# Eleven of thirteen projection tiles moved into the forgetting attention, and expert picks from 80 candidates with float16 look-ups

**Profile.** How to read it: one execution, slowest core, us unless ns; L and a number is a source line. 1 busy time by engine, 2 the same in 40 slices (tenths; PEclk the granted TensorE clock), 3 DMA queues, 4 the chain that set the end, 5 groups by cost and what they waited for, 6 DMA issues and landing times. The chain is left out here.

```text
span 3569.1 us, 48965 instructions
## 1 busy us (share of the span) xinstructions
PE 3132.2 (88%) x16720; PEld 1743.7 (49%) x16720; DVE 2368.9 (66%) x3962; ACT 1201.6 (34%) x1603; POOL 1709.4 (48%) x1016
## 2 busy tenths in 40 slices
PE   8699899779797999998999888867989998989997
PEld 3344677664344565555555555433434443434443
DVE  0420344556214889997999888558777877778878
ACT  1111111252113333333666665223333332333232
POOL 0311000002001354454566666668888878888783
PEclk9799555799898999999999999988999999999999
DMA  9223110222223355545799898988888878788785
GB/s 368 76 78 79 35 37 24 56 86 71 88 93 125 114 188 162 174 160 168 269 331 327 318 322 319 323 285 280 267 270 262 270 261 272 255 267 278 254 278 196
DMA packets 345486, 721.55 MB, mean 202 GB/s; under 512 B 31056, under 2 KB 177872, under 8 KB 339088
## 3 DMA queue, kind: packets, MB, share of 16 engines
q1 hardware_dynamic: 265840, 431.38, 35.2%
q0 software_dynamic: 79520, 288.53, 25.1%
HBM read 588.62 MB, written 131.20 MB: 202 GB/s over the span
## 5 line engine op out<-in xcount | busy, mean ns | idle before, releaser
L1284 PE MATMUL x_s<-h_hi,xu_hi 128*128 128x384 f16 x2048 | 679.1, 332 | 58.9 <-issue 31.6
L1285 PE MATMUL x_s<-h_lo,xu_hi 128*128 128x384 f16 x2048 | 678.7, 331 | 0.0
L1286 PE MATMUL x_s<-h_hi,xu_lo 128*128 128x384 f16 x2048 | 678.4, 331 | 0.0
L1877 PE MATMUL xo<-xv_hi,xa_hi 128*128 128x512 f16 x1536 | 472.4, 390 | 138.9 <-DVE xa_lo L1904 128.8
L1911 DVE SCALAR_TENSOR_TENSOR y_ffn<-gv_row,g_coef,y_ffn 128x1024 f32<-128x1024 f32 x256 | 455.7, 1780 | 204.5 <-DMA gv_row<-in_w_v,gv_idx 196.8
L1467 POOL TENSOR_TENSOR xu_lo<-xu_scaled,xu_hi 128x1024 f16<-128x1024 f32 x128 | 310.7, 2428 | 438.1 <-ACT xu_scaled L1381 437.7
L1545 DVE CUSTOM_DVE_ANT_0 g_junk<-g_row,h_rows 128x1024 f32<-128x1024 f32 x256 | 381.4, 1506 | 141.1 <-DMA g_row<-in_w_u,g_idx 138.3
L1877 PE MATMUL xo<-xv_lo,xa_hi 128*128 128x512 f16 x1536 | 469.1, 388 | 0.0
L1877 PE MATMUL xo<-xv_hi,xa_lo 128*128 128x512 f16 x1536 | 468.9, 388 | 0.0
L1495 POOL DMA_INDIRECT g_row<-in_w_u,g_idx x256 | 327.5, 1279 | 105.8 <-issue 50.1
L1823 POOL DMA_INDIRECT gv_row<-in_w_v,gv_idx x256 | 339.0, 1324 | 58.6 <-issue 51.7
(11 more groups left out here) (232 smaller groups left out, 4731.4 us busy)
## 6 DMA issues: line engine op xcount, KB each, us to landing
xu_raw<-in_w_u_turned SPq DMA_DIRECT2D x128, 512.0 KB, 5.6
xv_raw<-in_w_v SPq DMA_DIRECT2D x128, 512.0 KB, 6.1
acts<-x_act SPq DMA_DIRECT2D x128, 384.0 KB, 4.5
gates<-x_arena SPq DMA_DIRECT2D x48, 1024.0 KB, 8.9
xv_gate<-gates SPq DMA_DIRECT2D x64, 768.0 KB, 7.8
xv_act<-acts SPq DMA_DIRECT2D x128, 384.0 KB, 7.5
w_ada_ring<-in_w_ada SPq DMA_DIRECT2D x12, 2048.0 KB, 9.9
wq_raw<-in_w_query SPq DMA_DIRECT2D x16, 512.0 KB, 4.0
```

The source lines that it names most:

```text
L1284: nc.tensor.matmul(score[s][half][:, :], u_hi[:, s, c, :], h_hi[:, c, cols], start=(c == 0), stop=False)
L1285: nc.tensor.matmul(score[s][half][:, :], u_hi[:, s, c, :], h_lo[:, c, cols], start=False, stop=False)
L1286: mm = nc.tensor.matmul(score[s][half][:, :], u_lo[:, s, c, :], h_hi[:, c, cols], start=False, stop=(c == KD - 1))
L1877: mm = nc.tensor.matmul(out[2 * (tile % 4) + half][:, :], a[:, par, b, rows], v[:, par, b, half * BANK:(half + 1) * BANK], start=first, st ...
```

**Old kernel.**

- median of three runs: 3603.76 us
- the profiled execution: 3570.27 us, span 3569.1 us
- TensorE busy over the span: 3132.2 us (88%)
- VectorE busy over the span: 2368.9 us (66%)
- mean granted TensorE clock: 0.912
- projection tiles, first and last matmul start: 147.8 us, 353.4 us
- fox scores, first and last matmul start: 367.8 us, 655.0 us
- first expert scores of `peer_scores`: 1120.9 us
- first gate comparison of VectorE (`pg_equal`): 1697.8 us
- last expert scores: 2380.8 us

**Reference program.**

```python
h = rmsnorm(x, g_pre_mix) * (1 + sc1) + sh1
proj = h @ w_in                                  # 1024 x 2312
fq, fk, fv, ff, sq, sk, sv = split(proj)         # fox: 8 heads of 64; sliding window: 8 q heads, 2 kv heads
F = cumsum(log_sigmoid(ff + b_fgate))            # forget gates
fox = softmax(causal(fq @ fk.T * scale + F[q] - F[k])) @ fv
swa = sliding_window_attention(sq, sk, sv)       # window 128, ALiBi, sinks
x = x + gt1 * rmsnorm(concat(fox, swa) @ w_out, g_post_mix)

h = rmsnorm(x, g_pre_ffn) * (1 + sc2) + sh2
q = (h @ w_query).reshape(T, 8, 2, 128)
sc = einsum('thpd,hpkd->thpk', q, sub_keys)      # 128 keys per half
sv, si = top_k(sc, 16)                           # 16 best of each half, in descending order
cand = sv[:, :, 0, :, None] + sv[:, :, 1, None, :]     # 16 x 16 sums
cv, ci = top_k(cand.reshape(T, 8, 256), 16)
experts = si[0][ci // 16] * 128 + si[1][ci % 16]
gates = softmax(cv)
y = sum over e of gelu(h . w_u[e]) * gates[e] * w_v[e]
x = x + gt2 * rmsnorm(y, g_post_ffn)
```

**Change tried.** Tiles 0 and 4 (queries and keys of heads 0 and 1) stay in `project_in`. The other eleven are computed in `fox_attention`, in halves of 24 matmuls of 512 columns put between the units of the attention, with one accumulator bank and the copies, splits and stores of their own. The two output buffers of the attention now share a bank, and a unit's product with the values waits for the normalisation one unit later than before. The loops over pairs of heads are unrolled.

The pick takes 80 of the 256 candidate sums (the first row of 16, eight of each of the next seven rows, the first of each of the last eight). The place of a pick is turned into row and column by small operations. The look-ups of both indices are one comparison, one product, one half-sum in float16 and one reduction, all on VectorE, where before float32 arrays of 2048 elements were used and GpSimd made one of the products.

```diff
 def project_in(nc, dram, scratch, kept, h_hi, h_lo):
-        tiles = [... 8 fox tiles ...]; tiles += [... 5 swa tiles ...]
+        tiles = in_tiles(scratch)[:2]
...
-def fox_attention(nc, scratch, kept):
+def fox_attention(nc, dram, scratch, kept, h_hi, h_lo):
...
+        tiles = in_tiles(scratch)[2:]
+        STEPS = [(0, 2, 4, 6, 9, 12)] * 3 + [(0, 3, 6, 9)]
+        halves = {(it, u): 6 * it + n for it in range(FOX_H // 2) for n, u in enumerate(STEPS[it])}
...
-                    pe.wait_ge(mix_kept, it * NU + u + 1)
+                    pe.wait_ge(mix_kept, it * NU + u + 2)
...
+                def project(n):
+                    e, half = n // 2, n % 2
+                    pe.wait_ge(lo_made, e + 1)
+                    behind(pe, taken, n)
+                    for c in range(KD):
+                        for wt, h, first, last in ((w_hi, h_hi, c == 0, False), (w_hi, h_lo, False, False),
+                                                   (w_lo, h_hi, False, c == KD - 1)):
+                            mm = nc.tensor.matmul(acc[:, :], wt[:, e % 2, c, :],
+                                                  h[:, c, half * BANK:(half + 1) * BANK], start=first, stop=last)
+                    mm.then_inc(made, 1)
...
                 for u in range(NU):
                     if u + 2 < NU:
                         scores(u + 2)
+                    if (it, u) in halves:
+                        project(halves[it, u])
                     mix(u)
...
 def peer_scores(...):
+    HALF = TOPK // 2
+    CANDS = TOPK + (HALF - 1) * HALF + HALF
...
-                            pool.wait_ge(matched, r + 1)
-                            nc.gpsimd.tensor_tensor(cand_rest[:, :, :, :], cand_rest[:, :, :, :],
-                                                    idx_f[:, :, 1, None, :].broadcast_to([P, PH, TOPK, TOPK]),
-                                                    ALU.mult).then_inc(pooled, 1)
...
-                    ch.wait_alone(nc.vector.tensor_tensor(cand[:, :, :, :],
-                                                          val[:, :, 0, :, None].broadcast_to([P, PH, TOPK, TOPK]),
-                                                          val[:, :, 1, None, :].broadcast_to([P, PH, TOPK, TOPK]),
-                                                          ALU.add))
+                    nc.vector.tensor_tensor(cand[:, :, 0:TOPK], val[:, :, 0, 0:1].broadcast_to([P, PH, TOPK]),
+                                            val[:, :, 1, :], ALU.add)
+                    nc.vector.tensor_tensor(cand[:, :, TOPK:CANDS - HALF].rearrange("p h (a b) -> p h a b", b=HALF),
+                                            val[:, :, 0, 1:HALF, None].broadcast_to([P, PH, HALF - 1, HALF]),
+                                            val[:, :, 1, None, 0:HALF].broadcast_to([P, PH, HALF - 1, HALF]), ALU.add)
+                    ch.wait_alone(nc.vector.tensor_tensor(cand[:, :, CANDS - HALF:], val[:, :, 0, HALF:],
+                                                          val[:, :, 1, 0:1].broadcast_to([P, PH, HALF]), ALU.add))
...
-                    nc.vector.tensor_tensor(
-                        cand_rest[...], part[:, 1]..., iota[:, None, 0:TOPK]..., ALU.is_equal).then_inc(matched, 1)
-                    ch.wait(nc.vector.tensor_tensor(
-                        cand[...], part[:, 0]..., iota[:, None, 0:TOPK]..., ALU.is_equal))
-                    ch.wait(nc.vector.tensor_tensor(cand[:, :, :, :], cand[:, :, :, :],
-                                                    idx_f[:, :, 0, None, :].broadcast_to([P, PH, TOPK, TOPK]), ALU.mult))
+                    nc.vector.scalar_tensor_tensor(extra, row, HALF + 1.0, col, ALU.is_ge, ALU.mult)
+                    nc.vector.tensor_scalar(place[:, 0], row, 1.0, 0.0, ALU.subtract, ALU.max)
+                    ch.wait(nc.vector.tensor_scalar(place[:, 1], row, 1.0, float(HALF), ALU.is_equal, ALU.mult))
+                    ch.wait(nc.vector.tensor_tensor(place[:, 1], place[:, 1], col, ALU.add))
+                    nc.vector.tensor_tensor(place_h[:, 0:SLOTS, :], wide[0], wide[2], ALU.add)
+                    ch.wait(nc.vector.tensor_tensor(place_h[:, SLOTS:, :], wide[1], wide[2], ALU.subtract))
+                    ch.wait(nc.vector.tensor_tensor(
+                        pairs, place_h[:, :, None, :].broadcast_to([P, 2 * SLOTS, HALF, 2]),
+                        iota_half[:, 0:TOPK].rearrange("p (j c) -> p j c", c=2)[:, None, :, :]
+                        .broadcast_to([P, 2 * SLOTS, HALF, 2]), ALU.is_equal))
+                    ch.wait(nc.vector.tensor_tensor(
+                        hit, hit, idx_h.rearrange("p c h j -> p (c h) j")[:, :, None, :]
+                        .broadcast_to([P, 2 * PH, TOPK, TOPK]), ALU.mult))
+                    ch.wait(nc.vector.tensor_tensor(hit_half, both[:, :, 0:HALF], both[:, :, HALF:], ALU.add))
...
-                    nc.vector.tensor_reduce(found[:, 0, :], cand..., AX_X, ALU.add)
+                    nc.vector.tensor_reduce(found[:, 0:2, :].rearrange("p c n -> p (c n)"), hit_half, AX_X, ALU.add)
...
-                    op = nc.vector.tensor_reduce(found[:, 1, :], cand_rest..., AX_X, ALU.add)
```

More of the change, by code:

```diff
@@ L301, in _, with in_tiles @@
                 tr.then_inc(h_turn, 1)
+def in_tiles(scratch):
+    tiles = [(j * P, SCALE if j < 4 else 1.0, scratch["qk_fox"][2 * j:2 * j + 2, 0:HD, :]) for j in range(8)]
+    tiles += [(COL_SQ + j * P, SCALE if j < 4 else 1.0, scratch["qk_swa"][2 * j:2 * j + 2]) for j in range(5)]
+    return [tiles[j] for j in (0, 4, 1, 5, 8, 2, 6, 9, 3, 7, 10, 11, 12)]
 def project_in(nc, dram, scratch, kept, h_hi, h_lo):
@@ L333, in project_in @@
         w_view = dram["w_in"][0].rearrange("(k p) n -> p k n", p=P)
-        tiles = [(j * P, SCALE if j < 4 else 1.0, scratch["qk_fox"][2 * j:2 * j + 2, 0:HD, :]) for j in range(8)]
-        tiles += [(COL_SQ + j * P, SCALE if j < 4 else 1.0, scratch["qk_swa"][2 * j:2 * j + 2]) for j in range(5)]
+        tiles = in_tiles(scratch)[:2]
         NTL = len(tiles)
@@ L497, in fox_attention @@
         turned = ps("fx_t", [P, 2 * BANK])
-        mixed = [ps(f"fx_o{i}", [P, HD]) for i in range(2)]
+        mixed_both = ps("fx_o", [P, 2, HD])
+        mixed = [mixed_both[:, i, :] for i in range(2)]
+        acc = ps("fx_in", [P, BANK])
+        w = sb("fx_w", [P, 2, KD, P])
+        w_hi, w_lo = sb("fx_whi", [P, 2, KD, P], F16), sb("fx_wlo", [P, 2, KD, P], F16)
+        wide = sb("fx_rows", [P, 2, T])
         head_in = [sem(f"fx_in{i}") for i in range(2)]
@@ L503, in fox_attention @@
         stored = scratch["stored"]["fx_st"]
+        w_in = [sem(f"fx_w{i}") for i in range(2)]
+        hi_made, lo_made, made, taken = (sem(f"fx_{n}") for n in ("whi", "wlo", "wmade", "wtaken"))
+        wide_st = scratch["stored"]["i_st"]
+        TILE_ST = 32
         block = ctx.enter_context(nc.Block())
         NI = FOX_H // 2
+        w_view = dram["w_in"][0].rearrange("(k p) n -> p k n", p=P)
+        tiles = in_tiles(scratch)[2:]
+        NTL = len(tiles)
+        STEPS = [(0, 2, 4, 6, 9, 12)] * 3 + [(0, 3, 6, 9)]
+        halves = {(it, u): 6 * it + n for it in range(FOX_H // 2) for n, u in enumerate(STEPS[it])}
         order = [b for a in range(TT // 2) for b in (TT - 1 - a, a)]
@@ L513, in _, with load_w @@
         def _(sp):
-            def turn(it):
+            def load_w(e):
+                if e >= 2:
+                    sp.wait_ge(lo_made, e - 1)
+                sp.dma_start(w[:, e % 2], w_view[:, :, tiles[e][0]:tiles[e][0] + P]).then_inc(w_in[e % 2], 16)
+            load_w(0)
+            load_w(1)
+            for it in range(NI):
+                if it:
+                    for e in range(3 * it, min(3 * it + 2, NTL)):
+                        load_w(e)
+                    for e in range(3 * it - 3, 3 * it - 1):
+                        sp.wait_ge(wide_st[e % 2], TILE_ST * (e // 2 + 2))
                 for h in range(2):
@@ L518, in turn @@
                     head = it * 2 + h
[L519 to L523, removed]
+                    sp.dma_start(q[:, h, :], scratch["qk_fox"][head]).then_inc(head_in[h], 16)
+                    sp.dma_start(k[:, h, :], scratch["qk_fox"][head + FOX_H]).then_inc(head_in[h], 16)
+                    sp.dma_start(v[:, h, :, :], scratch["v"][:, head * HD:(head + 1) * HD]
                                  .rearrange("(b p) d -> p b d", p=P)).then_inc(head_in[h], 16)
-            turns(sp, NI, turn)
+                if 3 * it + 2 < NTL:
+                    load_w(3 * it + 2)
         @block.tensor
@@ L556, in weigh @@
                     pe.wait_ge(turn_kept, it * NU + u + 1 + 1)
-                    pe.wait_ge(mix_kept, it * NU + u + 1)
+                    pe.wait_ge(mix_kept, it * NU + u + 2)
                     for b in range(i + 1):
-                        mm = nc.tensor.matmul(mixed[u % 2][:, :], prob_t[:, u % 2, b * P:(b + 1) * P], v[:, h, b, :],
+                        mm = nc.tensor.matmul(mixed[u % 2], prob_t[:, u % 2, b * P:(b + 1) * P], v[:, h, b, :],
```

(124 more changed lines are left out.)

**Effect.** New time over old: 0.9619, so faster.

The change made the kernel faster: 3464.4 us, median of four runs (3447.05 to 3503.11), against 3598.27 us before (four runs). The ratio is 0.9619, with a 95% interval from 0.954 to 0.9698. Medians are of all executions of a kernel, while ratios leave out those more than 1.5% above its shortest. The profiled execution of the change took 3503.11 us, the longest of its four, with a mean granted clock of 0.928; the other three had 0.940 or 0.941.

A forecast was written before the change was run, and what follows sets the result against it. The prediction took TensorE to set the time from the input projection to the attention's end, and VectorE in the pick. From 3604 us it took 80 for the merged stage and 45 for the pick: 3479 us, range 3420 to 3545.

The forecast's parts named there:

- The long float16 runs raise the clock for most of the attention: Attention: runs of 24 float16 matmuls between float32 units raise TensorE's clock; its 1056 matmuls take some 172 us, not 295.
- Its size, 80 us: Projection and attention: 284 us where about 407 are spent; part of the 120 us is lost, so 80 us counted.
- The fall-back to 0.50 throughout: Merged stage: clock stays at 0.50, tiles take 225 us, total 3660 us; chance of any slower kernel 0.07.
- what the stage behind it would do: Sliding-window stage behind the attention: the forecast sum had no term for it, only 80 and 45 us taken off.
- TensorE needs some 530 of the 577 us of the pick: Pick: TensorE itself needs about 530 us of the 577, so some 45 us are gained.
- which part pays: Pick: 12 us a tile, about 95 us of VectorE work saved, 7 us a tile from searches of 80 elements, not 256.
- the float16 product: New look-up in the pick: float16 work of 4096 elements on VectorE, priced at 1.2 us per 2048.
- the half-sum: New look-up in the pick: float16 work of 2048 elements on VectorE, priced at 1.2 us.
- That VectorE sets the pace: Pick: VectorE, busy 95 of 100 us against TensorE's 92.5, sets the pace, 577 us for eight tiles.

**Why the prediction was right, and where a step of it missed.**

**The main cause of the gain** is TensorE's clock in the attention. Before, the attention's 294 us ran at a mean granted clock of 0.57, the eleven projection tiles took 112 us ahead of it, and with both in one stage the clock is 0.93 and the first sliding-window score comes 77 us earlier. That it is the clock, and not waits being filled, is shown by added work: with 192 float16 matmuls of no use put into the old attention, the stage fell from 294 to 251 us, TensorE's busy time in it from 278 to 227 us, and the kernel from 3607.44 to 3548.91 us (ratio 0.988, interval 0.9809 to 0.9951). The second cause is the pick of the experts, 576.9 us before and 529.4 after. The kernel before with only the projection tiles moved went from 3600.98 to 3537.16 us, with only the new pick from 3600.98 to 3547.39 us.

- **The long float16 runs raise the clock for most of the attention: right.** The kernel before had the decisive pair: in its attention, at clock 0.50 TensorE made 72 matmuls in 20 us and had no idle time by the profile, and at 1.00 it made 123 of the same kind. The whole merged stage has 0.93. The Trainium skill, page "TensorE: Matmul & The Clock Gate", section "What's actually happening", says that "the default state is throttled, and activity releases the throttle". The traces agree for the float16 runs; they also show float32 stages that TensorE filled, 20.00 of 20 us by the profile, and that stayed at 0.50 for up to 120 us on end (the sliding-window stage with only the projection tiles moved, 600 to 720 us of its trace). There activity did not release the throttle, and the measurement decides.
- **Its size, 80 us, made of 120 us from the clock less 40 us for waits and stretches at half the clock: right.** From the first score to the last output the merged stage took 324 us, and the first sliding-window score came 77 us earlier. The attention's own part, forecast as 172 us at the full clock, came out at 251 - 41 = 210 us with 192 useless matmuls in it and at 337 - 123 = 214 us with 576, so its gain over 294 us is about 80 us. The 40 us were a guess with no row behind them.
- **The fall-back to 0.50 throughout, forecast as the way to a slower kernel (3660 us): did not come** in that stage. It came in the next one.
- **Missed: what the stage behind it would do.** The sum took everything behind the attention as unchanged. The 500 matmuls of the sliding-window stage ran at 0.79 before and at 0.52 in the profiled execution of the change, and the stage took 147 us and not 101. The kernel with only the projection tiles moved, and the two kernels with useless matmuls in the attention, showed the same 145 to 147 us. With 48 more float16 matmuls inside that stage it took 103 us. The typical execution of the change (0.940 to 0.941 against 0.928) probably had this stage at the better clock: 77 us as in the change's trace, or 85 as with only the tiles moved, and 47 of the pick make 124 to 132 us, and 134 were measured. There is no trace of such an execution, so this stays an inference. It is also why the near hit, 3479 us forecast and 3464.4 measured, is in part luck: the execution with the slow sliding-window stage took 3503.11 us, and nothing in the forecast told the two apart. Why the sliding-window stage had 0.50 behind a fast attention in all four traces, and a part of it 1.00 behind a slow one in all three, is open. The 10 us that the profiled execution lost behind the last expert score are open too.
- **TensorE needs some 530 of the 577 us of the pick, so some 45 us are gained: right,** 529 us and 47.
- **Missed in the pick: which part pays.** The forecast built the gain on 12 us of VectorE work a tile, 7 of them from searching 80 candidates and not 256. The sum was good (97 us of VectorE time in all, 95 forecast), with the float16 product mis-sized at 2.4 us (it took 3.2) and the half-sum at 1.2 us (1.7). But the kernel before with only the float16 look-ups, all 256 candidates still searched, gave 44 of the 47 us while saving 42 of the 97 us (one execution). The smaller candidate set bought at most 3 us, and none in the kernel with only the new pick, whose pick took 534 us against 533. **That VectorE sets the pace, because it is busy 95 of 100 us, was the step that missed.** With the float16 look-ups alone VectorE is still busy 93 of 100 us late in the pick, and TensorE 100. By the timeline of the kernel before, what held TensorE up was an order on GpSimd: it ran the old look-up's second product ahead of low halves of the expert weights, and waited 35 us in all for VectorE's comparison before it could. In seven of eight tiles TensorE then stood idle until 10.7 us after the product had begun, 32 us in all. Without that product TensorE's time without work falls from 37 to 6 us and its busy time, at a clock of 1.00 and not 0.97, from 540 to 527 us; these two make the 44 us. The run took the product away and made VectorE's look-up shorter at once, so how far an earlier comparison on VectorE would have done it, with the product left on GpSimd, is not shown.

**What to carry to other kernels.**

Read the granted clock beside the busy share before pricing a move: a TensorE that is busy throughout at 0.50 has half its speed to give, and here float16 work that had to be done anyway was worth more between float32 matmuls than in a block of its own. Then look at the next stage too, as its clock can change without any change of its work. A high busy share does not make an engine the limit: look for what the limiting engine stands idle for, gap by gap. Here that was a product on a third engine, in order ahead of what TensorE needed. With TensorE at 527 of 533 us, the smaller candidate set, more than half of what VectorE saved, bought at most 3 us.

**What the runs showed that was not expected.**

- Added matmuls of no use made the kernel faster, by 1.2% in total and by 43 us in their stage.
- The clock of a float32 stage is not fixed by its work. In the kernel before, TensorE went from 0.50 to 1.00 in the last units of the attention and again in the middle of the sliding-window stage, with the same instructions on both sides; scores of 3.78 us a unit are followed by scores of 1.99 us (timeline of TensorE before: start, duration, line, instructions). The kernel with only the new pick runs the attention of before unchanged, and there TensorE had 0.98 from 480 to 500 us, where before's trace has 0.50.

```profile
702.14 3.78 PE L714 MATMUL sw_s<-sw_k,sw_q 64*128 64x256 f32 x8
705.85 1.97 PE L725 MATMUL sw_t<-ident,sw_p 128*128 128x128 f32 x8
707.61 2.76 PE L738 MATMUL sw_o<-sw_v,sw_pt 128*128 128x64 f32 x16
710.30 1.99 PE L714 MATMUL sw_s<-sw_k,sw_q 64*128 64x256 f32 x8
```

- Executions of one and the same kernel before differ by 81 us (3548.97 to 3630.22 us in thirteen runs), and the shortest has a mean clock of 0.921 and the longest of 0.894.
- A float32 product of 128x2048 took VectorE 6.2 us beside a product of GpSimd, and comparisons of the same size 2.3 to 2.5 us. No run has the product alone, so GpSimd's part in this is not shown.
